# A decoder layer stack on eight cores: weight chunks loaded into memory that has just become free, and three engines' orders changed near the end

## Chip, cores and metric

The kernel runs on one Trainium2 chip, on 8 cores that work independently on their own tokens. The metric is device time in microseconds of the slowest core; lower is better.

## What is computed

One inference step of a hybrid decoder layer, for a prompt of 512 tokens and 8 single-token samples (model width 1024, all in fp32):

```python
h = h + 0.5 * rms(SwiGLU_1(rms(h)))          # width 2816
qa, ka, va, qb, kb, vb, ga, gb = rms(h) @ w_in
oA = dilated sliding-window attention, 3 groups x 4 heads, merged by their softmax denominators
oB = stick-breaking attention, 8 heads     # samples read keys and values from a paged pool
h = h + rms((sigmoid(ga) * (oA @ p_a) + sigmoid(gb) * (oB @ p_b)) @ w_o)
h = h + 0.5 * rms(SwiGLU_2(rms(h)))
```

The outputs are the new h and the new rows of keys and values.

## The kernel before

Every core computes the first feed-forward layer and the keys and values for all 512 tokens, but the queries, the merge and the second feed-forward layer only for its own 66 rows (64 of the prompt, 2 samples). So the first part is many products over 512 columns, and the last part reads the same amount of weights for 66 rows.

**Weights as a stream.** All weights are cut into 96 chunks of 128x2048 numbers (1 MiB each), listed in `STREAM` in the order of use: `u`/`d` (first feed-forward layer), `kb vb qb ka va qa` (projections), `g0..g7` (gates), `pa pb0 pb1 wo0..wo3` (merge), then `G V D` (second feed-forward layer, 33 chunks; the last are `G10 V10 D8 D9 D10`). `AT[name]` is a chunk's place in this list.

**Three steps per chunk.** SyncE's queue (below "the load queue") loads a chunk into one of `R` = 6 places of the tile `raw` (`load`, L457). ScalarE makes its top part `w_hi` (`tops`, L613, in two halves), and the low part `w_lo = raw - w_hi` is a subtraction, again in two halves (`low` on VectorE, L952; `lo_half` on GpSimd, L544). Then TensorE does three products per tile, top x top, top x low, low x top (L1418 to L1420). `w_hi` and `w_lo` have `HL` = 3 places. Chunk n waits in the load queue until the low part of chunk n-6 is made (`wait_low`), since it takes that chunk's place. From `qb0` to `qa2` (12 chunks) GpSimd subtracts the first half and VectorE the second; from `g0` (`TAIL1`) on VectorE subtracts both.

**Orders by hand.** Each engine has its own instruction list, written out in program order, with semaphores between them. Nothing reorders it: an instruction that waits holds up all that stand behind it on its engine, on the load queue too.

**The places that matter here.**

- Load queue: after chunk `g3` it waits for the values of three projections to be copied (`wait_read`, L392), stores ten output pieces (L496, L501), and then loads `g4`, `g5`, the value caches, `g6`, `g7` and so on.
- GpSimd gathers the samples' keys (`key_b`) and then their values (`value_b`) from the page pool with indirect DMAs (L577), after its last subtraction.
- Sample scores on TensorE: L1808 with `qz_a` (queries spread over zeroed rows, L1237 to L1239 on VectorE), L1823 with `key_b`, L1868 with `pt_b` (weights turned, copied by ScalarE at L862).
- Merge on TensorE: `pa`, then `pb0` and `pb1` for each of two halves r = 0, 1 of the output columns (`last_pair`), two turns of `m_tok` (L1606), then `wo0` to `wo3`. `m_tok` is made on VectorE (L1293 to L1305) from the gates.
- Second feed-forward layer: for each of 6 blocks a gate product (`Ug`), an up product (`Uu`), `hidden` on VectorE (L1368), a turn on TensorE (`turn_hidden`, L1606), its top part on ScalarE (`turned_hidden`, L921), its low part on VectorE (`low_hidden`, L1376), and the down product `D`.

```python
def load(n):
    if n >= R:
        before = STREAM[n - R]
        wait_low(sp, before)
    sp.dma_start(raw[:, n % R, :], w_stream[n]).then_inc(raw_in[n % R], 16)
```

## Time and profile before

| | |
|---|---|
| median of 3 runs | 672.83 us (670.9 to 673.16) |
| the profiled execution | 665.52 us |
| its span, slowest core (core 3) | 663.7 us |
| spans of all cores | 657.9 to 663.7 us |
| granted TensorE clock, mean of core 3 | 0.990 |
| busy: PE, DVE, ACT, POOL | 642.3, 418.0, 284.8, 213.0 us |

PE is TensorE, DVE is VectorE, ACT is ScalarE, POOL is GpSimd, SPq is the load queue on SyncE. The ends of matmuls in the trace are modelled, so neighbouring ones overlap; the distance between two starts tells the pace. Times within a row are us from the start of the span.

### The profile page before, as it was taken

To read this page: it belongs to the slowest core of one execution; us is meant where nothing else is said; L and a number is where in the kernel's file an instruction comes from. 1 tells how busy PE (TensorE), PEld (TensorE's weight loads), DVE (VectorE), ACT (ScalarE), POOL (GpSimd) and SP (SyncE) were. 2 spreads that over 40 slices of the span, in tenths; PEclk is the share of its full clock that TensorE was granted. 3 is DMA by queue.
4 is the path that set the end of the run, shared out by engine and by line. 5 is a ranking of instruction groups with operands and counts; after the bars stand their busy time and mean duration, and the time that the engine had idled before them with its cause. 6 is when DMAs were issued, how large, how long until landed. Compare 5 with 4: busy or idle time off the path is not lost.

```text
span 663.7 us, 8703 instructions; the slowest of 8 cores (657.9 to 663.7 us)
## 1 busy us (share of the span) xinstructions
PE 642.3 (97%) x3566; PEld 516.3 (78%) x3566; DVE 418.0 (63%) x521; ACT 284.8 (43%) x344; POOL 213.0 (32%) x100
## 2 busy tenths in 40 slices
PE   9989999999999999999999999999999989999995
PEld 7767878787878787878789999998976645555572
DVE  4686363636262626362643598877677597898875
ACT  5741212121212121212112754675465657777764
POOL 0176362626262626262622600554370000000000
PEclk9989999999999999999999999999999999999999
DMA  7983313131313131313131121353579998899991
GB/s 190 310 285 125 127 64 127 63 127 63 127 64 126 65 126 64 127 63 127 63 127 64 65 81 76 130 188 128 189 151 296 322 333 309 276 325 342 340 345 36
DMA packets 20803, 108.83 MB, mean 164 GB/s; under 512 B 3584, under 2 KB 6658, under 8 KB 8666
## 3 DMA queue, kind: packets, MB, share of 16 engines
q1 hardware_dynamic: 19836, 105.50, 47.3%
q0 software_dynamic: 640, 2.10, 1.3%
q10 hardware_dynamic: 288, 0.68, 0.4%
q8 instruction: 28, 0.46, 0.3%
q14 instruction: 11, 0.09, 0.0%
HBM read 107.32 MB, written 0.95 MB: 163 GB/s over the span
## 4 chain that ended last, share of the span: by engine, by line
PE 71%; DVE 11%; DMA 10%; SPq 3%; ACT 2%; issue 1%; POOL 1%; DVEq 1%; ACTq 0%; POOLq 0%
PE bank L1418 23%; PE bank L1419 22%; PE bank L1420 22%; DMA raw<-w_stream 10%; DVE hid_lo L1019 4%; DVE w_lo L952 2%; SPq L465 1%; ACT w_hi L613 1%; DVE x_up L1014 1%; DVE x_up L1009 1%; DVE f L1032 1%; POOL w_lo L535 1%; SPq L468 1%; PE bank L1655 1%; DVE hid_hi L1017 1%
## 5 line engine op out<-in xcount | busy, mean ns | idle before, releaser
L535 POOL TENSOR_TENSOR w_lo<-raw,w_hi 128x1024 fp32r<-128x1024 f32 x64 | 161.8, 2549 | 201.9 <-ACT w_hi L603 201.9
L1418 PE MATMUL bank<-u_hi,w_hi 128*128 128x512 f32 (+2 forms) x464 | 168.1, 362 | 3.5 <-POOL w_lo L535 2.6
L1419 PE MATMUL bank<-u_lo,w_hi 128*128 128x512 f32 (+2 forms) x464 | 166.8, 359 | 0.0
L1420 PE MATMUL bank<-u_hi,w_lo 128*128 128x512 f32 (+2 forms) x464 | 166.6, 359 | 0.0
L952 DVE TENSOR_TENSOR w_lo<-raw,w_hi 128x1024 fp32r<-128x1024 f32 x108 | 142.2, 1358 | 34.9 <-ACT w_hi L613 34.5
L613 ACT ACTIVATE w_hi<-raw 128x1024 fp32r<-128x1024 f32 x120 | 120.6, 1055 | 60.0 <-PE bank L1420 39.7
L603 ACT ACTIVATE w_hi<-raw 128x2048 fp32r<-128x2048 f32 x34 | 65.3, 1921 | 174.3 <-PE bank L1420 170.7
L1418 PEld LDWEIGHTS bank<-u_hi,w_hi 128*128 128x128 f32 x464 | 87.9, 189 | 17.7 <-POOL w_lo L535 3.0
L1419 PEld LDWEIGHTS bank<-u_lo,w_hi 128*128 128x128 f32 x464 | 88.0, 190 | 12.9 <-issue 0.2
L1420 PEld LDWEIGHTS bank<-u_hi,w_lo 128*128 128x128 f32 x464 | 88.0, 190 | 12.7
L1418 PE MATMUL bank<-hid_hi,w_hi 128*128 128x512 f32 (+1 forms) x192 | 72.5, 377 | 1.9 <-DVE f L1032 1.7
L1009 DVE TENSOR_TENSOR x_up<-bank,rinv 128x512 f32<-128x512 f32 (+1 forms) x24 | 15.5, 646 | 90.5 <-PE bank L1420 90.5
L1419 PE MATMUL bank<-hid_lo,w_hi 128*128 128x512 f32 (+1 forms) x192 | 71.4, 372 | 0.0
L1420 PE MATMUL bank<-hid_hi,w_lo 128*128 128x512 f32 (+1 forms) x192 | 71.3, 371 | 0.0
L1418 PE MATMUL bank<-w_hi,u_hi 128*128 128x256 f32 (+2 forms) x200 | 66.8, 334 | 0.9 <-DVE u_lo L1345 0.9
L1419 PE MATMUL bank<-w_lo,u_hi 128*128 128x256 f32 (+2 forms) x200 | 66.0, 330 | 0.0
L1420 PE MATMUL bank<-w_hi,u_lo 128*128 128x256 f32 (+2 forms) x200 | 65.9, 330 | 0.0
L1032 DVE TENSOR_TENSOR f<-f,bank 128x512 f32<-128x512 f32 (+1 forms) x80 | 49.8, 655 | 21.6 <-PE bank L1420 21.6
L1019 DVE TENSOR_TENSOR hid_lo<-x_up,hid_hi 128x512 fp32r<-128x512 f32 (+1 forms) x24 | 57.3, 2386 | 1.8
L544 POOL TENSOR_TENSOR w_lo<-raw,w_hi 128x1024 fp32r<-128x1024 f32 x12 | 31.0, 2587 | 70.3 <-ACT w_hi L613 70.3
L660 ACT ACTIVATE sg<-sg 128x512 f32<-128x512 f32 (+1 forms) x24 | 14.3, 597 | 89.7 <-DVE sg L1002 89.7
L1002 DVE TENSOR_TENSOR sg<-bank,rinv 128x512 f32<-128x512 f32 (+1 forms) x24 | 15.5, 646 | 51.5 <-PE bank L1420 51.5
(248 smaller groups left out, 813.6 us busy)
## 6 DMA issues: line engine op xcount, KB each, us to landing
raw<-w_stream SPq DMA_DIRECT2D x94, 1024.0 KB, 8.0
h<-x_t SPq DMA_DIRECT2D x3, 512.0 KB, 8.9
raw<-w_stream SPq DMA_DIRECT2D x6, 256.0 KB, 9.5
bias_a<-bias_in ACTq DMA_DIRECT2D x1, 640.0 KB, 4.3
gain_rows<-gain_rows_in SPq DMA_DIRECT2D x1, 528.0 KB
h<-x_t SPq DMA_DIRECT2D x2, 256.0 KB, 3.9
raw<-w_stream SPq DMA_DIRECT2D x4, 128.0 KB, 4.6
key_a<-ka_cache SPq DMA_DIRECT2D x1, 416.0 KB, 5.5
```

The source lines that it names most:

```text
L535: done = pool.tensor_tensor(w_lo[:, i % HL, cols], w_raw(STREAM[i])[:, cols], w_hi[:, i % HL, cols].bitcast(F32), ALU.subtract)
L544: pool.tensor_tensor(w_lo[:, i % HL, cols], w_raw(c)[:, cols], w_hi[:, i % HL, cols].bitcast(F32), ALU.subtract).then_inc(lo_made, 1)
L603: act.activation(w_hi[:, i % HL, :], w_raw(STREAM[i]), ACT.Copy).then_inc(hi_made, 1)
L613: act.activation(w_hi[:, i % HL, cols], w_raw(c)[:, cols], ACT.Copy).then_inc(hi_made, 1)
L952: dve.tensor_tensor(w_lo[:, i % HL, cols], w_raw(c)[:, cols], w_hi[:, i % HL, cols].bitcast(F32), ALU.subtract).then_inc(low_made, 1)
L1002: dve.tensor_tensor(x, bank_of(result)[:, 0:x.shape[1]], rinv[:, columns(g)], ALU.mult).then_inc(read_of(result), 1)
L1009: dve.tensor_tensor(x, bank_of(result)[:, 0:x.shape[1]], rinv[:, columns(g)], ALU.mult).then_inc(read_of(result), 1)
L1019: dve.tensor_tensor(hid_lo[where], x, hid_hi[where].bitcast(F32), ALU.subtract).then_inc(hid_made, 1)
L1032: dve.tensor_tensor(f[:, t, at], f[:, t, at], src, ALU.add).then_inc(read_of(result), 1)
L1418: pe.matmul(out, a_hi, x_hi, start=first, stop=False)
L1419: pe.matmul(out, a_hi, x_lo, start=False, stop=False)
L1420: return pe.matmul(out, a_lo, x_hi, start=False, stop=last)
```

## The change

It does six things.

1. **Places by a table.** Chunk n is no longer placed at n mod 6. `_places` keeps a list of places in the order in which they come free. Four more join it (`JOINS`), each in memory whose tile is dead by then: place 6 (the first time at `p_t`, used once, for `g1`; later behind the gates), 7 (the start of `h`), 8 (where `value_b` was) and 9 (behind `m_tok`). A chunk in such a place waits for a result on TensorE, not for a low part. The ring is 7 deep from `g1` on, 8 from `V0`, 10 from `D1` and `G4` on.
2. **Subtractions.** VectorE subtracts both halves from `qb0` on; GpSimd's 12 half subtractions go (`TAIL1` gone, `lo_half` gone).
3. **Gathers.** `key_b` moves to memory that is free as soon as the last product with `u_hi` is done; the values are gathered after `bs3`, the keys after `va0_1`. The load of `bias_a` on ScalarE's queue moves ahead likewise.
4. **Scores on VectorE.** The `qz` copies stand ahead of `bias_of`, not behind it.
5. **Merge, on three engines.** The first turn of `m_tok` stands inside the last part of `pb`, the second inside `wo1`; VectorE and ScalarE follow that order.
6. **End of the last layer, on three engines.** The last turn stands inside `D8`; VectorE does `hidden(5)` ahead of the low part of `D9` and `low_hidden(5)` ahead of that of `D10`.

```diff
-TAIL1 = AT["g0"]
+RAWS = 10
+JOINS = {"va1": [(6, "va0_1")], "qa0": [(7, "va2")], "pb1": [(8, "so_b")], "G1": [(6, "wo_1"), (9, "wo_1")]}
+ONCE = "g1"
+def _places():
+    freed, at, behind = [(s, None, None) for s in range(R)], [], []
+    for n, name in enumerate(STREAM):
+        slot, split, result = freed[n]
+        at.append(slot)
+        behind.append((split, result))
+        freed += [(s, None, r) for s, r in JOINS.get(name, [])]
+        if name != ONCE:
+            freed.append((slot, name, None))
+    return at, behind
...
+    key_b = Placed(nc, u_at)("key_b", [P, 2 * SMP, 512])
+    raw_late = Placed(nc, u_at + 4 * CH)("raw_late", [P, CH])
...
             def load(n):
-                if n >= R:
-                    before = STREAM[n - R]
-                    wait_low(sp, before)
-                sp.dma_start(raw[:, n % R, :], w_stream[n]).then_inc(raw_in[n % R], 16)
+                split, result = RAW_BEHIND[n]
+                if split:
+                    wait_low(sp, split)
+                if result:
+                    wait_full(sp, result)
+                if result == "va0_1":
+                    sp.wait_ge(ux_split, 2)
+                sp.dma_start(w_raw(STREAM[n]), w_stream[n]).then_inc(raw_in[RAW_AT[n]], 16)
...
-            for c in ("va1", "va2", "qa0", "qa1", "qa2"):
-                lo_half(c)
             pool.wait_ge(idx_made, 1)
-            wait_full(pool, "va2")
+            wait_full(pool, "bs3")
+            for x in range(2 * SMP):
+                gather(value_b, vb_pool, x, value_b_in)
+            wait_full(pool, "va0_1")
+            pool.wait_ge(ux_split, 2)
             for x in range(2 * SMP):
                 gather(key_b, kb_pool, x, key_b_in)
...
             def low(c):
                 i = AT[c]
-                for part in range(i < TAIL1, 2):
+                for part in range(2):
...
+            add_b(0)
+            low("wo0")
+            low_m(0)
+            low("wo1")
+            add_b(1)
+            low("wo2")
+            low_m(1)
...
+                if b == UPS - 1 and ends_block(done, "G"):
+                    hidden(b)
+                if b == UPS - 1 and ends_block(done, "V"):
+                    low_hidden(b)
+                elif ends_block(done, "V"):
                     hidden(b)
                 if b == UPS - 1:
                     low(STREAM[i])
-            low_hidden(UPS - 1)
...
+            last_pair(("pb_0", "pb_1"), ("pb0", "pb1"), o_b_hi, o_b_lo, 0, first=True, between=lambda: turn_m(0))
             wait_read(pe, "mt_0")
+            rows_part(("wo_0", "wo_1"), "wo0", 2, mt_hi, mt_lo, 0, True, False)
+            rows_part(("wo_0", "wo_1"), "wo1", 2, mt_hi, mt_lo, 2, False, False, only=0)
+            turn_m(1)
+            rows_part(("wo_0", "wo_1"), "wo1", 2, mt_hi, mt_lo, 2, False, False, only=1)
```

**The load queue, from the loads of `va0` on.** `raw_once` is place 6, `raw_lane` place 7. Before:

```order
L457 DMA raw<-w_stream 128x2048 [waits low_made,lo_made] x10
L496 DMA vb_o<-v_b 2x512 [waits read2,read7,read5]
L496 DMA vb_o<-v_b 32x512 x2
L496 DMA va_o<-v_a_79 2x256
L496 DMA va_o<-v_a_79 32x256 x2
L496 DMA va_o<-v_a_81 66x512
L501 DMA ka_t<-ka_own 128x132 [waits read3]
L501 DMA ka_t<-k_a_80 512x1x66
L501 DMA kb_t<-kb_o 128x264
L457 DMA raw<-w_stream 128x2048 [waits low_made,lo_made] x2
```

Now:

```order
L490 DMA raw<-w_stream 128x2048 [waits low_made] x7
L526 DMA vb_o<-v_b 2x512 [waits read3,read5]
L526 DMA vb_o<-v_b 32x512 x2
L526 DMA kb_t<-kb_o 128x264
L490 DMA raw_once<-w_stream 128x2048 [waits ux_split,full7]
L490 DMA raw<-w_stream 128x2048 [waits low_made] x2
L490 DMA raw_lane<-w_stream 128x2048 [waits full2]
L490 DMA raw<-w_stream 128x2048 [waits low_made] x2
L534 DMA va_o<-v_a_79 2x256 [waits read3,read2,read7]
L534 DMA va_o<-v_a_79 32x256 x2
L534 DMA va_o<-v_a_81 66x512
L534 DMA ka_t<-ka_own 128x132
```

The loads of `g4`, `g5`, `g6` now stand ahead of the wait for the copied values and of six of the ten stores; `g1` waits for a result (`full7`) where it waited for a low part.

**VectorE in the merge, from the low part of `pb1` (before: of `pb0` and `pb1`) to the low part of the second turn.** Before:

```order
L952 TENSOR_TENSOR w_lo<-raw,w_hi 128x1024 [waits hi_made] x4
L1293 TENSOR_TENSOR m_tok<-gates,bank 66x512 [waits read2,full2]
L1293 TENSOR_TENSOR m_tok<-gates,bank 66x512 [waits read1,full4]
L952 TENSOR_TENSOR w_lo<-raw,w_hi 128x1024 [waits hi_made] x2
L1298 TENSOR_SCALAR gain_rows<-gain_rows 66x1024 [waits gain_rows_ready]
L1303 TENSOR_TENSOR gates<-gates,bank 66x512 [waits read2,full5]
L1305 TENSOR_TENSOR m_tok<-m_tok,gates 66x512
L1303 TENSOR_TENSOR gates<-gates,bank 66x512 [waits read0,full3]
L1305 TENSOR_TENSOR m_tok<-m_tok,gates 66x512
L1309 TENSOR_TENSOR mt_lo<-bank,mt_hi 128x264 [waits mt_top]
L952 TENSOR_TENSOR w_lo<-raw,w_hi 128x1024 [waits hi_made] x2
L1309 TENSOR_TENSOR mt_lo<-bank,mt_hi 128x264 [waits mt_top]
```

Now:

```order
L978 TENSOR_TENSOR w_lo<-raw,w_hi 128x1024 [waits hi_made] x2
L1318 TENSOR_TENSOR m_tok<-gates,bank 66x512 [waits read2,full2]
L1318 TENSOR_TENSOR m_tok<-gates,bank 66x512 [waits read1,full4]
L1324 TENSOR_TENSOR gates<-gates,bank 66x512 [waits read2,full5]
L1326 TENSOR_TENSOR m_tok<-m_tok,gates 66x512
L978 TENSOR_TENSOR w_lo<-raw_lane,w_hi 128x1024 [waits hi_made] x2
L1331 TENSOR_TENSOR mt_lo<-bank,mt_hi 128x264 [waits mt_top]
L978 TENSOR_TENSOR w_lo<-raw,w_hi 128x1024 [waits hi_made] x2
L1324 TENSOR_TENSOR gates<-gates,bank 66x512 [waits read0,full3]
L1326 TENSOR_TENSOR m_tok<-m_tok,gates 66x512
L978 TENSOR_TENSOR w_lo<-raw,w_hi 128x1024 [waits hi_made] x2
L1331 TENSOR_TENSOR mt_lo<-bank,mt_hi 128x264 [waits mt_top]
```

The second half of the sum (`gates`, `m_tok`) stands behind the low parts of `wo0` and `wo1`, and the low part of `wo2` ahead of the second `mt_lo`.

**VectorE at the end of the last layer, from the low part of `hh4` on.** The row of `w_lo` behind it is `D9` (and `D10` in the last). Before:

```order
L952 TENSOR_TENSOR w_lo<-raw,w_hi 128x1024 [waits hi_made] x4
L1376 TENSOR_TENSOR hid_lo_123<-bank,hid_hi_122 128x264 [waits hid2_top]
L952 TENSOR_TENSOR w_lo<-raw,w_hi 128x1024 [waits hi_made] x2
L1368 SCALAR_TENSOR_TENSOR hid_tok<-bank,stat,silu_132 66x256 [waits read6,full7]
L952 TENSOR_TENSOR w_lo<-raw,w_hi 128x1024 [waits hi_made] x2
L1376 TENSOR_TENSOR hid_lo_123<-bank,hid_hi_122 128x132 [waits hid2_top]
```

Now:

```order
L978 TENSOR_TENSOR w_lo<-raw_last,w_hi 128x1024 [waits hi_made] x2
L1406 TENSOR_TENSOR hid_lo_128<-bank,hid_hi_127 128x264 [waits hid2_top]
L1398 SCALAR_TENSOR_TENSOR hid_tok<-bank,stat,silu_137 66x256 [waits read6,full7]
L978 TENSOR_TENSOR w_lo<-raw,w_hi 128x1024 [waits hi_made] x2
L1406 TENSOR_TENSOR hid_lo_128<-bank,hid_hi_127 128x132 [waits hid2_top]
L978 TENSOR_TENSOR w_lo<-raw_value,w_hi 128x1024 [waits hi_made] x2
```

The last `hid_tok` has moved ahead of the low part of `D9`, and the last `hid_lo` ahead of that of `D10`.

## Rows read from the trace of the kernel before

**Rows 1.** TensorE's waits, 480 to 664 us of core 3: total, times, longest

```profile
PE bank L1606 <- DVE m_tok L1305: 2.0, 2, 1.1
PE bank L1418 <- DVE hid_lo L1376: 1.3, 2, 0.7
PE bank L1868 <- ACT pt_b L862: 1.2, 1, 1.2
PE bank L1418 <- DVE u_lo L1345: 0.9, 1, 0.9
PE bank L1808 <- DVE qz_b L1239: 0.8, 1, 0.8
...
PE bank L1418 <- DVE w_lo L952: 0.6, 1, 0.6
PE bank L1418 <- issue: 0.6, 1, 0.6
PE bank L1823 <- DMA key_b<-kb_pool,idx: 0.6, 1, 0.6
```

**Rows 2.** Stretches: length; busy PE, PEld, DVE, ACT, POOL; PEclk; DMA share; GB/s

```profile
413.00:490.00 77.00, 77.00 (x635) 72.78 (x635) 58.74 (x57) 47.66 (x69) 39.08 (x17) 1.00 0.44 152
540.00:560.00 20.00, 17.43 (x84) 10.85 (x82) 16.25 (x23) 13.37 (x19) 0.00 (x0) 0.91 1.00 342
600.00:620.00 20.00, 20.00 (x92) 11.95 (x91) 17.91 (x18) 15.01 (x17) 0.00 (x0) 1.00 0.99 339
640.00:664.00 24.00, 16.57 (x97) 11.40 (x95) 14.38 (x19) 12.01 (x18) 0.00 (x0) 0.94 0.37 127
```

**Rows 3.** VectorE's groups by line, 413 to 487 us (count | busy, mean ns)

```profile
L952 DVE TENSOR_TENSOR w_lo<-raw,w_hi 128x1024 fp32r<-128x1024 f32 x14 | 31.8, 2287 | 11.6 <-ACT w_hi L613 11.6
```

**Rows 4.** The same view, 500 to 664 us

```profile
L952 DVE TENSOR_TENSOR w_lo<-raw,w_hi 128x1024 fp32r<-128x1024 f32 x90 | 105.7, 1219 | 22.7 <-ACT w_hi L613 22.7
```

**Rows 5.** VectorE in order of time: one half beside GpSimd's, and one alone

```profile
415.18 2.57 DVE L952 TENSOR_TENSOR w_lo<-raw,w_hi 128x1024 fp32r<-128x1024 f32 x1 [1.11 <-ACT w_hi L613]
...
420.95 1.16 DVE L952 TENSOR_TENSOR w_lo<-raw,w_hi 128x1024 fp32r<-128x1024 f32 x1
```

**Rows 6.** GpSimd in order of time, the half of the same chunk

```profile
414.28 2.40 POOL L544 TENSOR_TENSOR w_lo<-raw,w_hi 128x1024 fp32r<-128x1024 f32 x1 [34.52 <-ACT w_hi L613]
```

**Rows 7.** GpSimd in order of time, the first gather of keys

```profile
484.41 1.93 POOL L577 DMA_INDIRECT key_b<-kb_pool,idx  x1 [0.17 <-issue]
```

**Rows 8.** ScalarE in order of time: qa0's top part starts at va0_1's end

```profile
472.10 2.01 ACT L613 ACTIVATE w_hi<-raw 128x1024 fp32r<-128x1024 f32 x2 [8.15 <-PE bank L1420]
```

**Rows 9.** VectorE in order of time, the low part of qa1

```profile
478.46 2.57 DVE L952 TENSOR_TENSOR w_lo<-raw,w_hi 128x1024 fp32r<-128x1024 f32 x1 [1.73 <-ACT w_hi L613]
```

**Rows 10.** The load queue's own waits, 470 to 500 us

```profile
SPq L392 <- ACT v_a L730: 6.0, 1, 6.0
```

**Rows 11.** The load queue in order of time, 395 to 664 us

```profile
489.83 0.89 SPq L457 DMA_DIRECT2D raw<-w_stream  x2
```

**Rows 12.** ScalarE in order of time: the top part of chunk pa

```profile
525.28 2.01 ACT L613 ACTIVATE w_hi<-raw 128x1024 fp32r<-128x1024 f32 x2 [3.72 <-DMA raw<-w_stream]
```

**Rows 13.** TensorE in order of time, first and last products of the merge

```profile
531.13 0.45 PE L1418 MATMUL bank<-w_hi,o_a_hi 128*66 128x512 f32 x1
...
547.21 0.63 PE L1418 MATMUL bank<-w_hi,mt_hi 128*66 128x512 f32 x1
...
556.57 0.40 PE L1420 MATMUL bank<-w_hi,mt_lo 128*66 128x512 f32 x1
```

**Rows 14.** VectorE in order of time, merge

```profile
536.80 1.27 DVE L1293 TENSOR_TENSOR m_tok<-gates,bank 66x512 f32<-66x512 f32 x2
```

**Rows 15.** The chain that ended last, in order of time, its last transfers

```profile
631.31 15.82 DMA raw<-w_stream
```

**Rows 16.** TensorE in order of time, end of the second feed-forward layer

```profile
648.04 0.45 PE L1418 MATMUL bank<-w_hi,hid_hi 128*66 128x512 f32 x1 [0.56 <-DVE hid_lo L1376]
...
653.58 0.45 PE L1418 MATMUL bank<-w_hi,hid_hi 128*66 128x512 f32 x1 [0.74 <-DVE hid_lo L1376]
```

126 lines of the change are left out of this document (63 added, 63 removed).

## The prediction, made before the changed kernel was run

> **What bounds the kernel.** I read the cores first, then busy time by stretch, then TensorE's waits, then each engine in order of time. From 413 to 490 us TensorE is busy in every microsecond [rows 2] and the list of its waits for 380 to 480 us is empty; the page says 97% for the whole span. So nothing in the projections can shorten the time unless it takes work from TensorE, and the change takes none. What can be won is the idle time behind 480 us. The reader is to see in [rows 1] that it comes in a dozen small gaps, 9 us with those too small for a row here, each with its own releaser: VectorE's `m_tok` (2.0), `hid_lo` (1.3), `u_lo` (0.9), `qz_b` (0.8), a low part (0.6), ScalarE's `pt_b` (1.2), the gathered keys (0.6), and 0.6 with no releaser. Besides, the granted clock is 0.91 in 540 to 560 us [rows 2]: for a while a product's row is 0.63 us long in place of 0.40 [rows 13], and its start comes about 0.2 us later than at the full clock of 2.4 GHz; the lower level is 1.2 GHz.
>
> Behind some of the gaps stands a transfer. The chain that ended last has a stretch of 15.8 us in the load of one chunk [rows 15], and another of the same kind ahead of it, and from 500 us on the DMA engines are at their limit, 339 to 342 GB/s [rows 2]. A chunk of 1.05 MB then takes 3.1 us, while TensorE needs 2.76 us for one: 92 rows in 20 us [rows 2], of which 87 or 88 are products, 12 per chunk, 0.23 us apart. So in the last 33 chunks the loads lose about 0.3 us per chunk and live on the lead that they had. It just does not last: TensorE waits for the first time at 648 us [rows 16].
>
> **Part 1, the places.** Before, the load queue stood 6.0 us at the wait for copied values [rows 10], made ten stores, and only at 489.8 us issued `g4` and `g5` [rows 11], though their places had been free for some 10 us. Now `g4`, `g5` and `g6` go as soon as `va2` and the low parts of `qa0` and `qa1` are there, near 481 us [rows 9]. That is a lead of 9 us, or three chunks, from 500 us on. The price is that `g1` waits for `va0_1` (472 us [rows 8]) and holds `g2` and `g3` behind it; they are needed 15 us or more later, so I cost this at nothing, and if that cover went, each microsecond of lateness would be one at the gates.
>
> With the lead, ScalarE no longer waits 3.7 us for chunk `pa` [rows 12]. Behind that wait stood the copy `pt_b`, for which TensorE idled 1.2 us [rows 1]. **Gain 1.2.** In the last layer the ring is ten deep. At about 555 us eight of its 33 chunks are in memory; the other 25 take 25 x 3.1 = 77 us, so the last lands near 632 us, 13 us ahead of its use. The transfers of [rows 15] leave the chain, and TensorE is the bound to its last block. The wait for the low part of `hh4` there (0.56 us [rows 16], part of the 1.3 at `hid_lo`) was VectorE running late behind the late `D8`; it goes. **Gain 0.55**, counted with part 6.
>
> **Part 2, the subtractions.** VectorE gets 12 more halves. A half costs 1.16 us where GpSimd is idle and 2.57 us beside GpSimd's, which ends 1.07 us before it [rows 5, 6]: the two take turns. All 14 halves of 413 to 487 us took 31.8 us [rows 3]; the 90 of the last stage 1219 ns each [rows 4]. So now 26 x 1.22 = 31.7 us. The extra work costs VectorE nothing, each low part is ready about 1.4 us sooner, and VectorE's 18 us of slack there [rows 2] stay. **0**, since TensorE does not wait there. Its bounds: a gain of 0 (no wait to remove), and the loss of the fourth rival.
>
> **Part 3, the gathers.** The keys were asked for at 484.4 us [rows 7] and TensorE waited 0.6 us for them [rows 1]. Now they are asked for at 472 us and needed at 499. **Gain 0.6.** The row shows the queue as cause as much as the start. The Trainium skill (SBUF — State Buffer, "A bandwidth-pool intuition that's wrong (but worth ruling out)") says that a DMA issued by GpSimd starves while VectorE copies in a mode with two ports, since its descriptors can't be written; by that the gathers, which now run among VectorE's copies and scalings, would stretch. No run so far shows it at this place, and with 27 us of room the sum stays.
>
> **Part 4, scores.** The `qz` copies, about 1 us of work, come ahead of the biases, so the wait of 0.8 us at L1808 goes [rows 1]. The exponentials start 1 us later, and what needs them (the turns) comes 10 us later. **Gain 0.8.**
>
> **Part 5, the merge.** Before, from 531.13 to 556.57 + 0.23: 25.7 us [rows 13]. Of this seven chunks at 2.76 and the turns are 20.2, the idle of 0.6 (no releaser), 0.6 (low part) and 2.0 (`m_tok`) is 3.2 [rows 1], and the low clock about 1.8 (nine products, each 0.2 later). Now I follow VectorE, from the start T of `pa`. With ScalarE no longer late, the low part of `pb0` is made by T + 1.2, that of `o_b` by T + 2.4, of `pb1` by T + 4.7; TensorE wants it at T + 4.4 and starts at 4.75 (the two waits of 1.2 shrink to 0.35). Then VectorE has `m_tok` twice (1.27 [rows 14]), the sum (1.4: two operations of that kind and a drain), `wo0` (2.3), `mt_lo` (0.4), `wo1` (2.3), the sum (1.4), `wo2` (2.3), `mt_lo` (0.4), the gain rows (0.6), `wo3` (2.3): 14.7 us, plus 0.35 of waiting for the first sum, so `wo3` is ready at T + 19.8. TensorE idles 0.3 at the first turn, 0.9 before `wo0`, 0.4 before `wo2` and 1.5 before `wo3`, and has a chunk and a half left (4.15): it ends at T + 24.0. **Gain 1.7.** VectorE is the bound, so a low clock inside the merge would be hidden by it; the gain is mostly that. Bounds: a loss of 0.5 if VectorE's small waits add up, a gain of 3.3 if all four gaps closed.
>
> **Part 6, the last block.** Let X be the end of `V10`. Before, `D10` started at 653.58 [rows 16], X + 6.1. Now VectorE stands at `hidden(5)` until X, then does it (0.5), `D9` (2.3), the low part of `hh5` (0.3) and `D10` (2.3): X + 5.6, while TensorE has only 4.4 us of work. So the order itself wins nothing (with the old order and loads in time I get X + 4.5); what is won is the 0.55 of part 1 and 0.2 of the small pieces. **Gain 0.75** with it; bounds 0 and 1.9.
>
> What stays: the wait for `u_lo` before the last layer (0.9 [rows 1]) with the small ones about it, and the last 6 us behind TensorE's end.
>
> **Sum.** 1.2 + 0.6 + 0.8 + 1.7 + 0.75 = 5.0 us. Against the profiled execution, 665.5, that gives 660.5. The median of the runs shown lies 7.3 us above that execution, for a reason the trace does not show; I take the difference over: 672.8 - 5.0 = **667.8 us**.
>
> **Rivals.**
>
> - *The clock rises too.* The 0.91 near 560 us, in a stretch as long as the one in the merge, goes because less idle time precedes it: 1.7 more, 666.1. For it: on other cores the low stretch lies at other places. Against it: the gaps right before it stay. 0.15.
> - *Only the waits for data go.* VectorE's chain in the merge and at the end is as long as before, and parts 5 and 6 give nothing: 672.8 - 2.6 = 670.2. For it: in both I find VectorE the bound. 0.13.
> - *The change doesn't do what it says.* The lead is eaten before 525 us, as 339 GB/s is the limit in any order; only parts 3 and 4 are left, at half their price: about 672. Against it: 77 us of transfers have 90 us of time. 0.08.
> - *Slower: VectorE becomes the bound of the projections.* If a half costs 2.57 us there for a reason other than GpSimd, 12 more are 30.8 us against 18.3 of slack [rows 2]: 12.5 lost, less part of the gain, about 683. It decides at a half of 1.5 us. Against it: 1.16 in [rows 5]. 0.03.
> - *The gathers are starved* until after 499 us, by the mechanism of part 3, and the 0.6 is not won: 668.4. 0.03. This is that page's rule.
>
> The forecast itself has 0.58.
>
> **Range and chances.** A change under 0.3%, 2.0 us, can't be told from none. Forecast, clock and gathers are on the side of faster but for their tails, the second rival for two thirds: 0.84. No change: 0.12. Slower: 0.04. The range runs from 664.5 (the clock case, with part 5 at its bound) to 671.0 (the second rival with part 5 slightly negative).
>
> **What would show it.** In the profile after: no wait at L1868's, L1808's and L1823's successors; VectorE's halves all near 1.2 us and GpSimd idle after 440 us; the loads of `g4` to `g6` near 481 us, and DMA share well under 1 in 500 to 540 us; no DMA in the chain behind 560 us; in the merge a wait of about 1.5 us for the low part of `wo3`; at the end one of about 1.2 us for `D10`. I am wrong if TensorE's waits sum to more than 7 us behind 480 us, if any wait appears between 413 and 480 us, or if ScalarE still waits for a chunk in the last layer.

## The result, and the profile after

The changed kernel takes 664.6 us (median of 4 executions) where the kernel before takes 673.0 beside it: a ratio of 0.989, 95% interval 0.987 to 0.991. Two later comparisons of the same pair gave 657.5 us and 0.991 (0.988 to 0.994), and 657.6 us and 0.988 (0.986 to 0.990). By these ratios the change saves 6 to 8 us; 667.8 was forecast, 5.0 below before. In some executions of these kernels two neighbouring cores or a whole die show a mean granted clock of 0.96 or less and everything takes longer: "undisturbed" below means the executions without that, and the ratios are made from those, except where said.

The profiled execution of the changed kernel took 665.1 us, span 663.3 (slowest core 5), no less than the profiled one of before. Where that comes from is at the end of this section. TensorE's waits there, 480 to 663 us (total, times, longest), stand against [rows 1]:

```profile
PE bank L1451 <- DVE w_lo L978: 2.2, 2, 1.3
PE bank L1451 <- DVE mt_lo L1331: 1.0, 2, 0.8
PE bank L1451 <- DVE u_lo L1375: 0.9, 1, 0.9
PE bank L1639 <- DVE h_o L1363: 0.7, 2, 0.5
PE bank L1752 <- DVE q_a L1171: 0.4, 1, 0.4
PE bank L1639 <- DVE m_tok L1326: 0.2, 1, 0.2
```

`qz_b`, `key_b`, `pt_b`, `hid_lo` and the wait without a releaser are gone, `m_tok` is down from 2.0 to 0.2, and every wait left is for VectorE: 5.4 us in place of 9. The list is the same on all eight cores. ScalarE, which waited 19.8 us for chunks behind 500 us on the slowest core of before, waits for none on this one. The load queue and GpSimd, in order of time:

```profile
480.46 0.33 SPq L490 DMA_DIRECT2D raw_lane<-w_stream  x1
480.83 1.34 SPq L490 DMA_DIRECT2D raw<-w_stream  x2
482.90 2.50 SPq L534 DMA_DIRECT2D va_o<-v_a  x4
...
486.76 7.06 SPq L490 DMA_DIRECT2D raw<-w_stream  x1
```

```profile
463.74 1.72 POOL L598 DMA_INDIRECT value_b<-vb_pool,idx  x1 [27.86 <-PE bank L1688]
...
472.09 0.94 POOL L598 DMA_INDIRECT key_b<-kb_pool,idx  x1 [2.62 <-PE bank L1453]
```

The stretches, columns as in [rows 2]:

```profile
413.00:490.00 77.00, 77.00 (x626) 72.77 (x627) 54.65 (x70) 47.34 (x69) 11.94 (x10) 0.99 0.56 175
540.00:560.00 20.00, 16.95 (x83) 10.41 (x82) 17.24 (x24) 14.18 (x22) 0.00 (x0) 0.94 1.00 334
600.00:620.00 20.00, 20.00 (x85) 11.95 (x84) 16.53 (x16) 14.75 (x16) 0.00 (x0) 0.90 0.99 340
```

With twelve halves more, VectorE is busy for less of the projections than before (54.65 us, 58.74 there), since GpSimd no longer slows it: the 26 halves of 413 to 487 us take 1217 ns each ([rows 3]: 14 of 2287). `g4` to `g6` go at 480.5 to 482 us, ahead of the stores ([rows 11]: 489.8), and the keys are asked for at 472.1 ([rows 7]: 484.4). One sign that the prediction named did not come: the DMA share in 500 to 540 us is not well under 1 but 0.97 to 1.02, as in before (0.98 to 1.02). The merge, first TensorE, then VectorE in order of time:

```profile
528.84 0.45 PE L1451 MATMUL bank<-w_hi,o_a_hi 128*66 128x512 f32 x1
...
547.92 0.45 PE L1451 MATMUL bank<-w_hi,mt_hi 128*66 128x512 f32 x1 [1.27 <-DVE w_lo L978]
...
551.90 0.40 PE L1453 MATMUL bank<-w_hi,mt_lo 128*66 128x512 f32 x1
```

```profile
532.88 1.27 DVE L1318 TENSOR_TENSOR m_tok<-gates,bank 66x512 f32<-66x512 f32 x2
534.66 0.68 DVE L1324 TENSOR_TENSOR gates<-gates,bank 66x512 f32<-66x512 f32 x1 [0.51 <-PE bank L1453]
...
544.58 0.42 DVE L1331 TENSOR_TENSOR mt_lo<-bank,mt_hi 128x264 fp32r<-128x264 f32 x1
544.92 0.68 DVE L1342 TENSOR_SCALAR gain_rows<-gain_rows 66x1024 f32<-66x1024 f32 x1
545.52 2.35 DVE L978 TENSOR_TENSOR w_lo<-raw,w_hi 128x1024 fp32r<-128x1024 f32 x2
```

The reader is to see that VectorE, after 0.51 us of waiting for the product of the first sum, has no idle time up to the low part of `wo3`, for which TensorE waits 1.27 us. The last block, TensorE and VectorE:

```profile
653.16 0.42 PE L1451 MATMUL bank<-w_hi,hid_hi 128*66 128x512 f32 x1 [0.95 <-DVE w_lo L978]
```

```profile
647.80 0.48 DVE L1398 SCALAR_TENSOR_TENSOR hid_tok<-bank,stat,silu 66x256 f32<-66x256 f32 x1 [1.85 <-PE bank L1453]
648.20 2.35 DVE L978 TENSOR_TENSOR w_lo<-raw,w_hi 128x1024 fp32r<-128x1024 f32 x2
650.47 0.28 DVE L1406 TENSOR_TENSOR hid_lo<-bank,hid_hi 128x132 fp32r<-128x132 f32 x1
650.67 2.34 DVE L978 TENSOR_TENSOR w_lo<-raw_value,w_hi 128x1024 fp32r<-128x1024 f32 x2
```

VectorE stands for `V10`'s last product (1.85 us), then makes four things one behind the other, and `D10` starts when the fourth is done.

**The stages.** To see where time went I took, from TensorE's rows in order of time, the starts of six instructions: the first product of the scores (`k_a,q_a`), the first of the merge (`w_hi,o_a_hi`), its last (`mt_lo`), the first of the last layer, the last product of `V10` and the last of `D10`. Between them, in us (the 4.9 between merge and layer are the same everywhere):

| kernel, slowest core | scores to merge | merge | last layer | last block |
|---|---|---|---|---|
| before, core 3 | 37.4 | 25.4 | 85.8 | 10.4 |
| changed, first profile, core 5 | 34.5 | 23.1 | 90.7 | 9.6 |
| changed again (second), core 5 | 34.5 | 23.1 | 84.4 | 9.6 |
| changed again (third), core 3 | 34.5 | 23.2 | 84.3 | 9.7 |

Against the second profile, span 655.3, the parts are 2.9 + 2.4 + 1.4 + 0.7 = 7.4 us, and the projections started 1.0 us earlier: 8.4 us in all, the difference of the spans (663.7 and 655.3). The 1.0 us is no gain of the change that these runs show: the first score starts at 488.5 to 493.7 us on the eight cores of before and at 488.7 to 492.7 in the second profile, so which core is the slowest is decided in large part ahead of 480 us. In the first profile the same parts were won and 4.9 us of layer lost. There the granted clock falls to 0.81 again and again. Stretches of the first profile (columns as in [rows 2]):

```profile
588.00:592.00 4.00, 4.00 (x17) 2.34 (x16) 2.78 (x3) 2.86 (x3) 0.00 (x0) 0.81 0.97 348
604.00:608.00 4.00, 4.00 (x17) 2.34 (x16) 3.22 (x4) 2.87 (x4) 0.00 (x0) 0.81 1.00 340
608.00:612.00 4.00, 4.00 (x17) 2.39 (x16) 3.21 (x4) 2.12 (x3) 0.00 (x0) 0.81 1.00 344
632.00:636.00 4.00, 4.00 (x19) 2.40 (x18) 3.60 (x5) 3.37 (x5) 0.00 (x0) 1.00 0.38 162
```

and of the second profile of the same kernel:

```profile
588.00:592.00 4.00, 4.00 (x22) 2.44 (x21) 3.60 (x4) 3.11 (x6) 0.00 (x0) 1.00 0.97 334
604.00:608.00 4.00, 4.00 (x22) 2.50 (x21) 3.50 (x3) 3.25 (x5) 0.00 (x0) 1.00 0.98 334
```

The transfers are the same (334 to 348 GB/s), the clock is not: it belongs to the occasion, not to the change. The changed kernel's undisturbed executions of the first comparison had mean clocks of 0.972 to 0.984, those of the later ones 0.993 and more. For before, the first comparison has no clocks on record.

### The profile page after: what moved, and what is told of

It is laid out like the page before. It is cut to its first block, busy times and chain, and to the rows that moved or that the text cites. A ratio compares the mean times of both kernels' runs of the same rounds, so it can differ in the third digit from the quotient of the medians.

```text
span 663.3 us, 8689 instructions; the slowest of 8 cores (658.6 to 663.3 us)
## 1 busy us (share of the span) xinstructions
PE 647.3 (98%) x3566; PEld 520.4 (78%) x3566; DVE 414.3 (62%) x533; ACT 284.9 (43%) x344; POOL 180.7 (27%) x88
## 4 chain that ended last, share of the span: by engine, by line
PE 83%; DVE 10%; DMA 2%; SPq 2%; POOL 1%; issue 1%; DVEq 1%; ACT 1%; POOLq 0%
PE bank L1451 26%; PE bank L1453 26%; PE bank L1452 25%; DVE hid_lo L1045 4%; DMA raw<-w_stream 2%; DVE w_lo L978 2%; SPq L498 1%; DVE x_up L1040 1%; DVE x_up L1035 1%; DVE f L1058 1%; POOL w_lo L568 1%; SPq L501 1%; PE bank L1688 1%; DVE hid_hi L1043 1%; PE bank L1705 1%
## 5 line engine op out<-in xcount | busy, mean ns | idle before, releaser
L568 POOL TENSOR_TENSOR w_lo<-raw,w_hi 128x1024 fp32r<-128x1024 f32 x64 | 161.9, 2550 | 201.6 <-ACT w_hi L623 201.6
L978 DVE TENSOR_TENSOR w_lo<-raw,w_hi 128x1024 fp32r<-128x1024 f32 x88 | 103.5, 1218 | 21.3 <-ACT w_hi L633 21.1
L633 ACT ACTIVATE w_hi<-raw 128x1024 fp32r<-128x1024 f32 x88 | 88.3, 1054 | 41.2 <-PE bank L1453 41.1
L1451 PE MATMUL bank<-w_hi,u_hi 128*128 128x256 f32 (+2 forms) x200 | 68.2, 341 | 0.9 <-DVE u_lo L1375 0.9
L1452 PE MATMUL bank<-w_lo,u_hi 128*128 128x256 f32 (+2 forms) x200 | 67.4, 337 | 0.0
L1453 PE MATMUL bank<-w_hi,u_lo 128*128 128x256 f32 (+2 forms) x200 | 67.3, 336 | 0.0
L1451 PEld LDWEIGHTS bank<-hid_hi,w_hi 128*128 128x128 f32 x192 | 36.2, 188 | 11.8 <-DVE f L1058 5.2
```

What stands on the lines that cost most here:

```text
L568: done = pool.tensor_tensor(w_lo[:, i % HL, cols], w_raw(STREAM[i])[:, cols], w_hi[:, i % HL, cols].bitcast(F32), ALU.subtract)
L633: act.activation(w_hi[:, i % HL, cols], w_raw(c)[:, cols], ACT.Copy).then_inc(hi_made, 1)
L978: dve.tensor_tensor(w_lo[:, i % HL, cols], w_raw(c)[:, cols], w_hi[:, i % HL, cols].bitcast(F32), ALU.subtract).then_inc(low_made, 1)
L1451: pe.matmul(out, a_hi, x_hi, start=first, stop=False)
L1452: pe.matmul(out, a_hi, x_lo, start=False, stop=False)
L1453: return pe.matmul(out, a_lo, x_hi, start=False, stop=last)
```

## The experiments

Each variant is the changed kernel with the edit named. The table has its medians (of all executions, and of the undisturbed ones), its ratio to before, and the stages of the slowest core of its profile (scores to merge on all eight cores). Differences in the text are between undisturbed medians; of the changed kernel these are 657.1 and 657.6.

| run | median us | undisturbed | ratio (95%) | scores to merge | merge | layer | last block |
|---|---|---|---|---|---|---|---|
| first again | 657.5 | 657.1 | 0.991 (0.988 to 0.994) | 34.5 to 34.6 | 23.1 | 84.4 | 9.6 |
| ring of six | 657.7 | 657.7 | 0.992 (0.990 to 0.995) | 34.5 to 34.6 | 23.1 | 84.4 | 9.6 |
| old end | 655.4 | 655.4 | 0.988 (0.986 to 0.991) | 34.5 (core 6) | 23.1 | 84.3 | 8.3 |
| old merge | 660.4 | 659.7 | 0.995 (0.993 to 0.997) | 34.5 (core 4) | 25.4 | 85.8 | 9.7 |
| old loads | 658.3 | 658.1 | 0.977 (0.969 to 0.984) | 34.5 to 34.6 | 23.1 | 84.7 | 10.2 |
| old GpSimd | 660.4 | 659.8 | 0.980 (0.972 to 0.988) | 34.5 to 40.4 | 23.0 | 84.3 | 9.6 |
| old gathers and qz | 671.7 | 659.0 (of two) | none | 35.2 to 35.6 | 23.1 | 85.8 | 9.7 |
| combined version | 656.5 | 656.5 | 0.974 (0.967 to 0.981) | 34.5 to 34.6 | 22.5 | 85.8 | 8.3 |
| before, again | 667.9 | 666.7 | 1.002 (1.000 to 1.004) | 36.5 to 43.8 | 24.1 | 86.1 | 10.4 |
| second again | 657.6 | 657.6 | 0.988 (0.986 to 0.990) | 34.5 | 23.2 | 84.3 | 9.7 |
| old loads and GpSimd | 665.5 | 664.1 | 0.999 (0.997 to 1.001) | 36.2 to 42.8 | 23.1 | 84.4 | 11.3 |
| old qz | 660.5 | 658.5 | 0.989 (0.987 to 0.991) | 35.2 to 35.3 | 23.1 | 84.3 | 9.7 |

In the comparison of rows five to eight the kernel before itself ran at 676.5: in ten of its eleven executions two or more cores had a mean clock near 0.95, and the ratios there include some of these. The changed kernel did not run beside them. So there the times of the variants can be set beside one another, and beside the 657.1 and 657.6 of two other occasions only with care: below about 1 us nothing can be told from them.

**The changed kernel again.**

> The changed kernel once more, as the base for the others and to see its granted clock. The two profiled executions differ by only 0.4 us of span (663.7 and 663.3), though the medians differ by 8.4, and the one of the kernel before had a clock of 0.990 where all timed runs of the changed one have 0.972 to 0.984. Theory A (the gaps that went are worth 5 us at equal clock, and the profiled execution of before was one at an unusually high clock): the ratio is 0.985 to 0.992 again, and the changed kernel's clock 0.975 again. Theory B (the change itself lowers the clock in the last layer, which takes back part of the gain): the kernel before, timed beside it, has a clock near 0.99 and yet the larger time.

657.5 us, waits line for line as shown above. The clock was 0.993 and more this time, and the gain is there all the same (0.991): neither theory A's clock of 0.975 nor theory B's lowering by the change came true. The low clock of the first comparison was the occasion's.

**The four places taken away**, the order of the load queue kept:

```diff
-JOINS = {"va1": [(6, "va0_1")], "qa0": [(7, "va2")], "pb1": [(8, "so_b")], "G1": [(6, "wo_1"), (9, "wo_1")]}
-ONCE = "g1"
+JOINS = {}
+ONCE = None
```

> The four added places are taken away (the ring is 6 deep, each load waits for a low part); everything else of the change stays. Theory A (terms add up): slower than the changed kernel by 1.8 us (1.2 for the late chunk pa before pt_b, 0.55 at hh4), and more where loads are later than in the profiled execution of before; ratio to before 0.990 to 0.993. Theory B (the lead makes transfers and products coincide for longer and so lowers the clock): the granted clock of the last layer rises from 0.90 towards 1, and the kernel is as fast as the changed one or faster.

657.7 us, 0.6 above the changed kernel and within the intervals. The wait for `pt_b` is on no core. ScalarE waits 8.6 us for chunks behind 500 us where it waited for none, and on the slowest core this never reaches TensorE. On other cores it does: on three of the eight `hid_lo` or a low part is waited for again and the last block takes 10.0 to 10.5 us in place of 9.6. So of theory A the 1.2 us for `pt_b` missed, and the 0.55 at the end is there in part, on cores that were not the slowest.

**The last block in its old order** (on VectorE `hidden` stands again behind the low part of `D9` and `low_hidden` behind that of `D10`, on ScalarE `turned_hidden` behind the top parts, on TensorE the turn behind the whole of `D8`; two of the lines):

```diff
-                if STREAM[i] == f"D{BLK - 1}":
-                    turned_hidden(UPS - 1)
...
+            turned_hidden(UPS - 1)
```

> The order of the last block is undone on TensorE, VectorE and ScalarE; everything else stays. I worked out that the new order wins nothing where the loads are in time: D10 then starts 5.6 us after V10's end with the new order and 4.5 with the old one. So theory A: faster than the changed kernel by 1.1 us (0.2%), and the wait for D10's low part, 1.3 us in the profile after, nearly gone. Rival: the new order is worth its 0.5 to 0.8 us, since in the old one the turn of the last block comes late and D10 waits for the low part of hh5: slower by 0.5 or more.

655.4 us, 1.7 below the changed kernel; the intervals of the two ratios overlap, so the time alone would not show it. But the last block is 8.3 us in place of 9.6 on all eight cores. VectorE's rows at that place:

```profile
638.58 2.36 DVE L977 TENSOR_TENSOR w_lo<-raw,w_hi 128x1024 fp32r<-128x1024 f32 x2 [0.52 <-ACT w_hi L633]
640.86 0.47 DVE L1397 SCALAR_TENSOR_TENSOR hid_tok<-bank,stat,silu 66x256 f32<-66x256 f32 x1
641.26 2.35 DVE L977 TENSOR_TENSOR w_lo<-raw_value,w_hi 128x1024 fp32r<-128x1024 f32 x2
```

A low part fills the time in which VectorE, in the changed order, stands for `V10` with 1.85 us idle. Theory A holds: with loads in time the new order of the last block costs 1.3 us.

**The merge in its old order** (VectorE: `wo0`, gain rows, both sums, `mt_lo`, `wo1`, `mt_lo`, `wo2`; ScalarE and TensorE likewise):

```diff
-            add_b(0)
             low("wo0")
-            low_m(0)
-            low("wo1")
-            add_b(1)
-            low("wo2")
-            low_m(1)
             dve.wait_ge(gain_rows_ready, 16)
             dve.tensor_scalar(gain_rows[:, 1, :], gain_rows[:, 1, :], 0.5, None, ALU.mult)
+            add_b(0)
+            add_b(1)
+            low_m(0)
+            low("wo1")
+            low_m(1)
+            low("wo2")
```

> The order of the merge is undone on TensorE, VectorE and ScalarE; everything else stays. Theory A: VectorE bounds the merge in the new order, TensorE's two turns bound it in the old one, and the old one is slower by 1.0 to 1.7 us; its profile shows 2.0 us of waits for m_tok and a stretch at half clock behind them. Rival (only waits for data counted): within 0.5 us of the changed kernel, as VectorE's work from pb1 to wo3 is the same in both orders.

659.7 us, 2.6 above, more than expected. TensorE's waits show the old picture of [rows 1], on all eight cores:

```profile
PE bank L1639 <- DVE m_tok L1326: 2.0, 2, 1.1
PE bank L1451 <- DVE w_lo L978: 1.6, 2, 1.0
...
PE bank L1451 <- issue: 0.6, 1, 0.6
```

The merge is 25.4 us long on the slowest core, as before, against 23.1. On three other cores, with the same waits, it is 24.1 (in before on two of eight, in its second profile on five): there little or no low clock falls into it (granted clock 0.95 to 1.00 in 530 to 555 us, 0.91 to 0.93 on the others). So the order itself is worth 1.0 us, and 1.1 to 1.3 more where the clock falls. The layer behind it is 1.4 longer on the slowest core.

**The load queue as before** (and the ring of six):

```diff
-            loads("va0", "g1")
+            loads("va0", "g4")
+            wait_read(sp, "vb1_1")
+            wait_read(sp, "va0_1")
+            wait_read(sp, "va2")
...
-            load(AT["g7"])
+            loads("g4", "g6")
```

> The changed kernel without the four places (ring of six again) and with the load queue in its old order: all ten stores ahead of g4, the caches ahead of g6, g7 after them. Everything else stays as changed. Theory A (what removed the waits for pt_b and hid_lo is the order of the load queue): ScalarE again waits 3 to 4 us for chunk pa, TensorE's waits for pt_b (about 1.2) and hid_lo or a low part ahead of V10 (about 0.5 to 1.3) come back, and the time is 2 to 3 us above the changed kernel: ratio to before about 0.995. Theory B (the loads were not what held them; the earlier low parts and the order of the merge did it): waits as in the changed kernel, ratio 0.991.

658.1 us. Of the two waits only `hid_lo` comes back (0.5 us, last block 10.2; 9.9 to 11.5 on the eight cores), `pt_b` on none: ScalarE does not stand for chunk `pa`, and its copy of `pt_b` is ready 5.1 us ahead of its use on every core, as in the changed kernel. So half of theory A: the queue, with the places, removed `hid_lo`; alone it did not remove `pt_b`.

This run also shows something about the gathers. They are issued as early as in the changed kernel, among the same subtractions on VectorE, but the keys land 6.0 to 8.4 us after their issue (the four cores whose record is whole), in the changed kernel 7.5 to 16.4 (all cores of three profiles), with the ring of six and the new queue 6.0 to 11.2 (four cores). In the changed kernel six loads, `g1` to `g6`, go out at 472 to 482 us beside them; here `g1` to `g3` have gone by then and the others go from 485 us on. The DMA share in 480 to 490 us is 0.95 to 1.01 there and 0.37 to 0.55 here. What lengthens the gathers is the transfers beside them.

**GpSimd as before**, with twelve halves and only then the gathers, keys first:

```diff
+            for c in ("va1", "va2", "qa0", "qa1", "qa2"):
+                lo_half(c)
             pool.wait_ge(idx_made, 1)
-            wait_full(pool, "bs3")
+            wait_full(pool, "va2")
             for x in range(2 * SMP):
-                gather(value_b, vb_pool, x, value_b_in)
+                gather(key_b, kb_pool, x, key_b_in)
```

> The changed kernel with GpSimd's work as before: it makes the left half of the low part of twelve chunks again, and only then gathers, keys first. Theory A (the subtractions cost and save nothing, since TensorE does not wait in 413 to 480 us; only the gathered keys return): a wait of about 0.6 us for key_b behind 484 us, VectorE's halves there near 2.3 us beside GpSimd's, the low parts of qa0 and qa1 and with them g5 and g6 1 to 2 us later, ratio about 0.992. Theory B (the earlier low parts feed the lead of the loads): a wait for chunk pa or pt_b too, 1 to 2 us more, ratio 0.993 to 0.994.

659.8 us. Both theories missed the size: the wait for the keys is not 0.6 but, on the slowest core (6),

```profile
PE bank L1875 <- DMA key_b<-kb_pool,idx: 2.9, 1, 2.9
```

and the cores differ: from the first score to the merge four take 34.5 us, one 35.4, the others 38.2, 39.3 and 40.4. On core 5, where TensorE does not wait, the four gathers of keys land 9.1 to 10.2 us after their issue; on core 6 after 9.8 to 14.0, and it asked for them 3 us later, as all its work is later. On core 0, which takes 40.4 us,

```profile
500.98 5.92 PE L1875 MATMUL bank<-key_b,qz_b 128*32 128x128 f32 x32 [2.98 <-DMA key_b<-kb_pool,idx]
```

the 32 products of the keys, 3.3 us where nothing is waited for, take 5.9: the clock has fallen behind the wait, which costs as much again. `pt_b` stays away here too: its copy is 5.1 us ahead of its use.

**Late gathers and the old order of qz, with GpSimd's halves left out:**

```diff
-            wait_full(pool, "bs3")
+            wait_full(pool, "va2")
...
+            bias_of(0)
+            bias_of(1)
             dve.wait_ge(qz_zero, 2)
```

> The changed kernel with two small things undone: GpSimd asks for the gathered rows where it did before (keys behind va2, values behind bo3 and bs3), and VectorE adds the biases ahead of the copies qz. Theory A: the wait for qz_b comes back with about 0.8 us; that for key_b does not come back in full, since with no subtractions on GpSimd the keys are asked for near 475 us and not 484; ratio 0.992 to 0.993. Theory B (those waits only move idle time that another wait takes over, the merge being bound by VectorE): the 0.8 shows up in the list of waits, but a later wait is shorter by the same, ratio 0.991.

The two executions in which all cores kept a clock of 0.99 and more took 659.7 and 658.3 us. The waits are 0.7 for `qz_b` and 1.1 in place of 0.4 for `q_a`, none for `key_b`: with no halves ahead of them the keys were asked for 12.9 us ahead of the first score on the slowest core (480.2 us), where the slowest of the variant above had 9.3. They landed 9.0 to 13.1 us after their issue (the four cores whose record is whole) and came in time on all eight cores. So it is enough that GpSimd's halves are gone; the early place of the gathers adds room. Theory A for `qz_b` and `key_b`. From the first score to the merge it is 0.7 to 1.1 us longer; the longer wait for `q_a`, on the slowest core alone, lies ahead of that stage.

**A version that puts the findings together:** old end, and the gain rows scaled where VectorE idled.

```diff
             low("pa")
+            dve.wait_ge(gain_rows_ready, 16)
+            dve.tensor_scalar(gain_rows[:, 1, :], gain_rows[:, 1, :], 0.5, None, ALU.mult)
             wait_full(dve, "so_a")
```

> The changed kernel with the last block in its old order and the scaling of the gain rows moved out of VectorE's chain in the merge to where VectorE idled 3.6 us, behind the low part of pa. Theory A (in the merge VectorE's chain is the bound up to the low part of wo3): the wait ahead of wo3 falls from about 1.3 to 0.7 or less, and the time is 0.6 us below the variant with the old end alone: ratio to before about 0.9875, some 2.2 us under the changed kernel. Theory B (the chain is bound by TensorE's products and the turns in turn): the wait moves to another place, ratio 0.9883 as with the old end alone.

```profile
PE bank L1447 <- DVE w_lo L977: 0.7, 1, 0.7
```

The wait before `wo3` is 0.7 in place of 1.3, the merge 22.5 us in place of 23.1, the last block 8.3. Theory A for the mechanism (on one core of the eight the last block took 9.7, with 0.9 of waits for `hid_lo`). The time, 656.5 us, is 1.6 below the variant with the old loads beside it; whether it beats the variant with the old end alone (655.4 on another occasion) can't be told, since its slowest core had 85.8 us of layer in place of 84.3. By its stages it is 1.9 us shorter than the changed kernel; by the times, with no changed kernel beside it, that is likely and not shown.

**The kernel before, again.**

> The kernel before, unchanged, to see in a profile what its runs of 672 to 677 us have that its profiled execution of 665.5 us (and runs of 662 to 665 us) had not. In the long runs the records show a mean granted clock near 0.948 on two neighbouring cores and 0.99 and more on the others. Theory A (the granted clock of two cores stays lower for one long stretch, and TensorE's waits are the same): if the profile falls into such a run, one stretch of tens of microseconds shows a granted clock well under 1.00 and the list of waits is that of the earlier profile; 672 to 677 us. Theory B (something is late in such runs, a gather or a load): a wait of several microseconds that the earlier profile lacks. If the profile falls into a run of 662 to 665 us, it tells neither.

The profile fell into an execution of 666.7 us, which tells neither theory from the other. It showed something else. On cores 5, 6 and 7 TensorE waits 5.2 to 6.0 us at the scores. Core 7, TensorE and then VectorE:

```profile
501.12 1.06 PE L1808 MATMUL bank<-key_a,qz_a 128*32 128x128 f32 x4 [6.04 <-DVE qz_b L1239]
```

```profile
490.77 0.56 DVE L1201 TENSOR_TENSOR sc<-bank,bias_a 128x384 f32<-128x384 f32 x1 [1.03 <-issue]
496.59 0.42 DVE L1204 TENSOR_TENSOR sc<-bank,bias_a 128x256 f32<-128x256 f32 x1 [5.26 <-remote]
497.10 0.82 DVE L1207 TENSOR_REDUCE stat<-sc 128x1 f32<-128x640 f32 x1
```

VectorE stood still for 5.26 us in the middle of the biases, with `qz` queued behind them, though the product that it needed (L1725, 490.49 us) had long been made. The word "remote" says that no event of this core ended it. The clock falls behind it:

```profile
490.00:500.00 10.00, 5.07 (x36) 2.77 (x32) 3.63 (x8) 0.92 (x2) 2.88 (x4) 0.86 0.95 205
500.00:520.00 20.00, 18.88 (x132) 14.16 (x133) 15.00 (x36) 13.74 (x21) 0.00 (x0) 0.82 1.00 310
```

TensorE is busy for half of 490 to 500 us, and for the next 20 us the granted clock is 0.82 of the full 2.4 GHz, so part of the time at the lower level of 1.2. The same stall stood in the first trace of before, on two cores that I had not read (0 and 1, 3.0 us at the scores each). Core 1 there:

```profile
496.82 1.06 PE L1808 MATMUL bank<-key_a,qz_a 128*32 128x128 f32 x4 [3.04 <-DVE qz_b L1239]
```

**The changed kernel again, as a base.**

> The changed kernel, unchanged, as the base for the two variants that run beside it. Theory A: 657 to 658 us, clock 0.995 and more, waits as in the earlier profiles. If the low clock of two cores is a matter of the chip and the hour alone, it shows here as often as in the kernel before.

657.6 us, TensorE's waits as before, no wait marked "remote" on VectorE. The signs that the prediction named against itself include a wait of ScalarE for a chunk in the last layer. In the first two profiles there is none on any core; here the slowest core has 2.5 us of it, 1.6 at the longest, and TensorE does not feel it.

**Loads, subtractions and gathers as before; only the orders stay changed.**

```diff
-JOINS = {"va1": [(6, "va0_1")], "qa0": [(7, "va2")], "pb1": [(8, "so_b")], "G1": [(6, "wo_1"), (9, "wo_1")]}
+JOINS = {}
-            loads("va0", "g1")
+            loads("va0", "g4")
...
+            for c in ("va1", "va2", "qa0", "qa1", "qa2"):
+                lo_half(c)
```

> The changed kernel without the four places, with the load queue, the subtractions and the gathers as before; only the orders of the scores, the merge and the last block stay changed. Alone, neither the old loads nor the old work of GpSimd brought back ScalarE's wait of 3.7 us for chunk pa or TensorE's of 1.2 us for pt_b. Theory A (the two together did: the low parts of the chunks ahead of the ring came later, and the loads behind the stores): a wait for pt_b near 1.2 us and one for key_b near 0.6 us, some 2 to 3 us above the changed kernel. Theory B (the order of the scores and of ScalarE's tops removed pt_b): no wait for pt_b, 1 us above.

664.1 us, 6.5 above the changed kernel beside it and not to be told from before (0.999). Neither theory expected that size. Alone, the old loads cost about 1 us and old GpSimd 2 to 3. Slowest core:

```profile
PE bank L1874 <- DMA key_b<-kb_pool,idx: 5.2, 1, 5.2
PE bank L1467 <- DVE w_lo L994: 2.3, 2, 1.3
PE bank L1467 <- DVE hid_lo L1422: 1.5, 1, 1.5
```

Here every core waits for the keys, 1.4 to 5.2 us, and VectorE shows "remote" idle of 1.0 to 2.2 us on four. `pt_b` is waited for on none, but what stood behind that wait is back. Core 2, ScalarE and then TensorE:

```profile
523.35 2.02 ACT L649 ACTIVATE w_hi<-raw 128x1024 fp32r<-128x1024 f32 x2 [3.75 <-DMA raw<-w_stream]
525.26 0.25 ACT L898 ACTIVATE pt_b<-bank 128x128 f32<-128x128 f32 x1
```

```profile
525.65 1.12 PE L1919 MATMUL bank<-pt_b,value_b 128*64 128x1 f32 x32
```

On six of the eight cores ScalarE stands 2.7 to 3.9 us for chunk `pa`, as on all eight of before (2.7 to 4.5), and as in no variant with only one of the two undone. The copy of `pt_b` is then ready 0.1 to 3.0 us ahead of its use on those six, where it was 5.1 with only one undone. TensorE did not wait for it because it had itself been held 1.4 to 3.0 us by the keys on these cores. In the two profiles of before the wait for `pt_b` stands on five cores, which had all waited 1.0 us or less for the keys. So theory A was right that the two together brought the late chunk back, and its wait is hidden behind a longer one.

**The old order of qz alone.**

> The changed kernel with the biases ahead of the copies qz again, the gathers left as changed. Theory A (each part is worth its wait): waits of 0.7 for qz_b and 1.1 in place of 0.4 for q_a, 1.2 to 1.5 us above the changed kernel. The variant with this and the late gathers showed a granted clock of 0.951 on two neighbouring cores in 4 of 7 runs, as the kernel before does. Theory C (the idle time of TensorE that this order brings near 500 us is what the lower clock follows): such runs of 670 to 672 us appear here too, and not in the changed kernel beside it. Theory D (the lower clock has nothing to do with this order): they appear in neither or in both.

658.5 us, ratio 0.0015 above the changed kernel's: 0.9 to 1.0 us, within the intervals. The wait for `qz_b` is 0.7, that for `q_a` stays at 0.4, and from the first score to the merge it is 35.3 us in place of 34.5: theory A with 0.8, not 1.2 to 1.5. Of its 7 executions two had the clock of 0.951 to 0.954 on two cores, of the changed kernel's 6 none. Over all occasions a pair of cores at 0.94 to 0.96 stands in 25 of 56 executions of before, in 5 of 7 and 2 of 7 of the two variants with the old `qz` order, in 3 of 13 with the old loads and GpSimd, and in 1 of 52 of the changed kernel and the other variants. On one occasion it was 5 of 7 against none of 17. So the lower clock does depend on the kernel, against theory D. That idle time near 500 us is what brings it, theory C, is not shown: the variant with old GpSimd alone waits up to 3.0 us there and has none in 6.

## Why the prediction held, and where its steps were off

The sign was right, and the time lay inside the range of 664.5 to 671.0, by 0.1 us. That it did is partly luck. The gain was larger than forecast: by the ratio 0.989 it is 7.4 us of 673.0 (5.8 to 8.9), where 5.0 were forecast, and on the two later occasions 6 and 8. And the level of both kernels belongs to the occasion. The forecast was taken from the 672.8 of before, 7.3 us above its profiled execution for no known reason; on that occasion the changed kernel lost 6.3 us of its last layer to a lower clock (90.7 against 84.4), and later undisturbed executions of before took 662 to 668. Whether before had lost its 7.3 us in the same way, or to two cores at a low clock, is not on record. By its parts:

**What bounds the kernel** held: TensorE is busy for all 77 us from 413 to 490. **Part 2** held for VectorE: its slack is still there (22 us), and the 12 halves cost nothing. But its 0 left out what their going does for others: without them the gathers start early enough on every core (the variant with late gathers), and chunk `pa` is no longer late (next paragraph).

**Part 1 had the chain right and its cause only in part.** It gave 1.2 us (`pt_b`) and 0.55 (`hid_lo`) to the lead of the loads, from their new order and the added places. `hid_lo` came from these two: 0.6 us of last block on the slowest core with both undone, the size forecast; with the places alone undone it came back on three cores of eight, none of them the slowest. For `pt_b` the chain (late chunk `pa`, late copy) was right, but the lead alone was not its cure: with the old loads alone, or old GpSimd alone, the copy stays 5.1 us ahead of its use, and only both together make `pa` late again. The prediction had part 2 at nothing here. What the wait itself is worth can't be read off, since where it is short the wait for the keys is long: the two trade.

**Part 3 was mis-sized**, and with it the stage. Priced from core 3, the gathers, `qz` and `pt_b` made 2.6 us; on that core the stage shrank by 2.9. But core 3 was one of the quieter ones there. On the eight cores of before the stage took 36.0 to 40.8 us in one execution and 36.5 to 43.8 in another, and of the changed kernel 34.5 or 34.6 on every core in three. The kernel's time is its slowest core's. What differs between them is the wait for the keys and VectorE's stall, and the experiments show that it takes GpSimd's late gathers, and more so the old load queue with them: alone 34.5 to 40.4, together 36.2 to 42.8. The slack of the late gathers is about two microseconds where they come in time, and what they need swings by more than that from core to core (the last one 9.1 us from issue to landing on one core and 14.0 on another of the same profile); a miss costs its wait and then a low clock, up to 6 us together, not 0.6. The rule on starved gathers (the Trainium skill, SBUF — State Buffer) did not show. In the first profile of the changed kernel, issued at 472 to 476 us among VectorE's subtractions, the keys landed 11.2 to 15.6 us later, 9 us ahead of their use. That is longer than in before (4.3 to 13.1 us, two cores whose record is whole). But with the old loads and the same work on VectorE they took 6.0 to 8.4, so it is the transfers beside them that lengthen them.

**Part 4**, 0.8 forecast, measures 0.7 to 0.8.

**Part 5**, 1.7 forecast, measures 2.4 on the slowest core: 23.3 us from first product to end against 24.0 worked out (25.7 before, the old order in the variant 25.6). The chain of VectorE was followed rightly (low part of `wo3` 19.0 us behind the start, T + 19.8 forecast; waits of 0.8, 0.3 and 1.3 where 0.9, 0.4 and 1.5 were forecast); it runs 0.7 us shorter. The low clock inside the old merge cost 1.3 us where it fell (25.4 against 24.1), not 1.8, and on cores where it did not fall the gain is 1.0.

**Part 6**, 0.75 forecast, measures 0.7, with `D10` at X + 5.4 where 5.6 was worked out. That the old order with loads in time would be 1.1 us better is borne out: 1.3.

**The rival "the clock rises too"**, 1.7 us more, came true on the slowest core of the later profiles (layer 84.4 in place of 85.8) and on four and five of their other cores; the remaining three and two kept 85.8. In the first profile it did not. Forecast and rival together are 6.7 us, in the middle of what the three comparisons gave; the prediction had given that sum a chance of 0.15.

Open: what "remote" is that holds VectorE for up to 5.3 us in the middle of the biases. At 1 us and more it was seen in the three profiles with GpSimd's old work and the old load queue together, in none of eleven others; the DMA engines are 95% busy there. Open too is why so many executions of before, and almost none of the changed kernel, have two cores at a clock of 0.95.

## What to carry to other kernels

The time of a kernel on eight cores is that of its slowest core, which is another one from run to run: before pricing a wait, read it on all cores, and compare a whole stage between two fixed instructions, since waits behind one another trade. Two parts that cost about 1 and 2 to 3 us alone can cost 6.5 together, so undo them together as well as one by one. And where a wait does not come back, look whether what stood behind it did: it may be hidden by a longer one. Last, an order that moves a wait for TensorE ahead of work that was ready, as in the last block here, gives the hidden work's time away.
